# Expert outputs added to residual rows and stored inside the expert rounds, in place of a last combining stage

## The edit

The residual rows h are stored to a DRAM tensor `sums_d` during the merge. Routing marks empty slots with an index beyond the tables, so that an indirect transfer with a bounds check leaves such rows out, and works out by matrix products a gate for each slot and whether a slot holds a token's second expert in order of blocks. VectorE multiplies the hidden rows by the gate in the operation that also multiplies by the up product. In each round GpSimd gathers the block's rows of `sums_d` into `acc`, VectorE adds them to the down product, and three indirect stores write the sum: to `sums_d` where the token has another expert ahead, to the prompt output or to the sample output where it has none. A gather of round p+1 waits for the store to `sums_d` of round p. The copy of the down product by ScalarE, the slot-ordered store, the zero fill of the spare blocks and the stage `combine` are gone. The first expert's rows and down weights are fetched during routing.

```diff
-                pool.memset(zeros, 0.0).then_inc(s_zero, 1)
-                pool.wait_ge(s_zero, 1)
-                pool.wait_ge(s_acc, 2)
-                spare = k.ys[EXPERTS * BLOCK:(EXPERTS + SPARE) * BLOCK].rearrange("(p b) (j n) -> p (b j) n", p=P, n=W)
-                pool.dma_start(spare, zeros.unsqueeze(1).to_broadcast([P, SPARE * (D // W), W])).then_inc(s_spare, 16)
...
+                    sp.wait_ge(s_h, i + 1)
+                    sp.dma_start(dram_rows(k.sums, i), k.h[0:rows_of(i), ORDER[i], :]).then_inc(s_start, 16)
...
+                    dve.tensor_tensor(token_of[:, j], whose[:, j].bitcast(F32), routing(k, "token1").unsqueeze(2).to_broadcast([P, T, B]),
+                                      ALU.mult).then_inc(q_whose, 1)
...
-                dve.tensor_copy(k.order[:], k.ps[:, SUM, 0:E + SPARE])
+                found = k.ps[:, SUM, 0:B]
+                chain.link(dve.tensor_scalar(beyond[:], found, 0.5, float(BEYOND), ALU.is_lt, ALU.mult))
+                dve.scalar_tensor_tensor(out=k.order[:, :, 0], in0=found, scalar=-1.0, in1=beyond[:], op0=ALU.add,
+                                         op1=ALU.add).then_inc(q_order, 1)
+                chain.link(dve.scalar_tensor_tensor(out=base[:], in0=found, scalar=-1.0, in1=beyond[:], op0=ALU.add, op1=ALU.add))
...
+                for j in range(2):
+                    choosing.tt(later[:, j], block_of[:, j], block_of[:, 1 - j], ALU.is_gt)
+                    dve.tensor_tensor(gate_of[:, j, :, 2], whose[:, j].bitcast(F32), later[:, j].unsqueeze(2).to_broadcast([P, T, B]), ALU.mult)
+                    for n, part in enumerate((gate_h, gate_l)):
+                        ins = dve.tensor_tensor(gate_of[:, j, :, n], whose[:, j].bitcast(F32),
+                                                part[:, j].bitcast(F32).unsqueeze(2).to_broadcast([P, T, B]), ALU.mult)
+                    ins.then_inc(q_gate, 1)
+                dve.wait_ge(q_gs, 1)
...
+            @block.sync
+            def _(sp):
+                sp.dma_start(k.w2, io["w_down"][0, 0].rearrange("(p j) n -> p j n", j=DE // P)).then_inc(k.s_w2, 16)
...
+                pool.wait_ge(q_order, 1)
+                pool.tensor_copy(k.x_row[:], k.order[:, 0, 0:1]).then_inc(q_row, 1)
+                pool.wait_ge(q_row, 1)
+                pool.indirect_dma_start(out=k.x, out_offset=None, in_=k.xn,
+                                        in_offset=bass.IndirectOffsetOnAxis(ap=k.x_row[:], axis=0),
+                                        bounds_check=TOKENS - 1, oob_is_err=False).then_inc(k.s_x, 16)
...
+                for j in range(2):
+                    pe.wait_ge(q_gate, j + 1)
+                    for i in range(T):
+                        n = rows_of(i)
+                        mm = pe.matmul(k.ps[:, GATE, 0:3 * B], hot[0:n, j, i, :], gate_of[0:n, j, i].rearrange("p a b -> p (a b)"),
+                                       start=j + i == 0, stop=j == 1 and i == T - 1)
+                mm.then_inc(q_gs, 1)
...
-        def times_up(dve):
-            return dve.tensor_tensor(hid[:], hid[:], k.ps[:, 3, :], ALU.mult)
-        def keep_y(act):
-            return act.copy(y[:], k.ps[:, 5:7, :].rearrange("p b n -> p (b n)"))
+        def times_up(dve, e):
+            gate = k.gate[:, e:e + 1] if isinstance(e, int) else k.gate[:, bass.ds(e, 1)]
+            return dve.scalar_tensor_tensor(out=hid[:], in0=hid[:], scalar=gate, in1=k.ps[:, 3, :], op0=ALU.mult, op1=ALU.mult)
+
+        def add_y(dve):
+            return dve.tensor_tensor(y[:], k.ps[:, 5:7, :].rearrange("p b n -> p (b n)"), acc[:], ALU.add)
+
+        def gather_rows(pool, index, landed):
+            pool.indirect_dma_start(out=x[:], out_offset=None, in_=k.xn, in_offset=bass.IndirectOffsetOnAxis(ap=index, axis=0),
+                                    bounds_check=TOKENS - 1, oob_is_err=False).then_inc(landed, 16)
+
+        def gather_sums(pool, landed):
+            pool.indirect_dma_start(out=acc[:], out_offset=None, in_=k.sums, in_offset=bass.IndirectOffsetOnAxis(ap=s_at[:], axis=0),
+                                    bounds_check=TOKENS - 1, oob_is_err=False).then_inc(landed, 16)
+
+        def scatter_sums(pool, landed):
+            pool.indirect_dma_start(out=k.sums, out_offset=bass.IndirectOffsetOnAxis(ap=y_row[:, 0:1], axis=0), in_=y[:], in_offset=None,
+                                    bounds_check=TOKENS - 1, oob_is_err=False).then_inc(landed, 16)
+
+        def scatter_prompt(pool, landed):
+            pool.indirect_dma_start(out=k.y_rows, out_offset=bass.IndirectOffsetOnAxis(ap=y_row[:, 1:2], axis=0), in_=y[:], in_offset=None,
+                                    bounds_check=SEQ - 1, oob_is_err=False).then_inc(landed, 16)
+
+        def scatter_sample(pool, landed):
+            pool.indirect_dma_start(out=y_sample, out_offset=bass.IndirectOffsetOnAxis(ap=y_row[:, 2:3], axis=0), in_=y[:], in_offset=None,
+                                    bounds_check=NS - 1, oob_is_err=False).then_inc(landed, 16)
 
...
-                def store(p):
-                    sp.wait_ge(s_yk, p + 2)
-                    sp.sem_inc(s_go, 1)
-                    sp.dma_start(one(ys, p), y[:]).then_inc(s_ys, 16)
-                sp.dma_start(w2[:], one(W2, 0)).then_inc(s_w2, 16)
                 load13(1)
                 load13(2)
                 with sp.Fori(1, E - 2) as e:
                     load2(e)
                     load13(e + 2)
-                    store(e - 1)
-                for e in (E - 2, E - 1):
-                    load2(e)
-                    store(e - 1)
-                store(E - 1)
-                sp.wait_ge(s_ys, 16 * (E + 1))
+                load2(E - 2)
+                load2(E - 1)
...
-                with pool.Fori(0, E) as e:
+                pool.sem_inc(s_free, 1)
+                pool.tensor_copy(s_at[:], k.order[:, 0, 0:1])
+                pool.tensor_copy(y_row[:], k.order[:, 0, 1:4]).then_inc(s_y_row, 1)
+                pool.wait_ge(s_y_row, 1)
+                gather_sums(pool, s_acc)
+                for e in (1, 2, 3):
                     pool.wait_ge(s_xt, e + 1)
-                    pool.tensor_copy(row[:], k.order[:, bass.ds(e, 1)]).then_inc(s_row, 1)
-                    pool.wait_ge(s_row, e + 1)
+                    pool.tensor_copy(row[:], k.order[:, e, 0:1]).then_inc(s_row, 1)
+                    pool.wait_ge(s_row, e)
+                    gather_rows(pool, row[:], s_x)
+                pool.wait_ge(s_acc, 16)
+                pool.tensor_copy(s_at[:], k.order[:, 1, 0:1]).then_inc(s_y_row, 1)
+                pool.wait_ge(s_y_row, 2)
+                pool.wait_ge(s_yk, 2)
+                scatter_sums(pool, s_sum)
+                scatter_prompt(pool, s_out)
+                pool.wait_ge(s_sum, 16)
+                gather_sums(pool, s_acc)
+                scatter_sample(pool, s_out)
+                with pool.Fori(4, E) as e:
+                    pool.wait_ge(s_xt, e + 1)
+                    pool.tensor_copy(row[:], k.order[:, bass.ds(e, 1), 0]).then_inc(s_row, 1)
+                    pool.wait_ge(s_row, e)
                     pool.sem_inc(s_gp, 1)
-                    pool.indirect_dma_start(out=x[:], out_offset=None, in_=k.xn,
-                                            in_offset=bass.IndirectOffsetOnAxis(ap=row[:], axis=0)).then_inc(s_x, 16)
+                    gather_rows(pool, row[:], s_x)
+                    pool.wait_ge(s_out, 32 * (e - 3))
+                    pool.wait_ge(s_acc, 16 * (e - 2))
+                    pool.sem_inc(s_free, 1)
+                    pool.tensor_copy(s_at[:], k.order[:, bass.ds(e - 2, 1), 0])
+                    pool.tensor_copy(y_row[:], k.order[:, bass.ds(e - 3, 1), 1:4].rearrange("p a b -> p (a b)")).then_inc(s_y_row, 1)
+                    pool.wait_ge(s_y_row, e - 1)
+                    pool.wait_ge(s_yk, e - 1)
+                    pool.sem_inc(s_gp, 1)
+                    scatter_sums(pool, s_sum)
+                    scatter_prompt(pool, s_out)
+                    pool.wait_ge(s_sum, 16 * (e - 2))
+                    pool.sem_inc(s_gp, 1)
+                    gather_sums(pool, s_acc)
+                    scatter_sample(pool, s_out)
+                for p in (E - 3, E - 2, E - 1):
+                    pool.wait_ge(s_out, 32 * p)
+                    pool.wait_ge(s_acc, 16 * (p + 1))
+                    pool.sem_inc(s_free, 1)
+                    if p < E - 1:
+                        pool.tensor_copy(s_at[:], k.order[:, p + 1, 0:1])
+                    pool.tensor_copy(y_row[:], k.order[:, p, 1:4]).then_inc(s_y_row, 1)
+                    pool.wait_ge(s_y_row, p + 2)
+                    pool.wait_ge(s_yk, p + 2)
+                    scatter_sums(pool, s_sum)
+                    scatter_prompt(pool, s_out)
+                    if p < E - 1:
+                        pool.wait_ge(s_sum, 16 * (p + 1))
+                        gather_sums(pool, s_acc)
+                    scatter_sample(pool, s_out)
```

(85 more changed lines are left out.)

109 lines of the change are left out of this document (34 added, 75 removed).

## The computation

```
x = h + moe(rms_norm(h))              # h: 1024 prompt and 32 sample rows of 1024 f32
g = argmax(xn @ w_rg); top 2 of the 8 experts of group g
gates = softmax(groups)[g] * softmax(top 2)
moe(row) = sum over its 2 experts e of gate_e * (silu(xn @ w1[e]) * (xn @ w3[e])) @ w2[e]
```

## The kernel as it stood

| what | value |
|---|---|
| time, median of 3 (range) | 1903.81 us (1901.78 to 1908.56) |
| span of the profiled execution (its own time is recorded as this span alone) | 1898.6 us |
| mean granted TensorE clock over the span | 0.923 of full |
| busy in 1400 to 1580 us: PE, DVE, ACT, POOL | 180.0, 161.3, 143.1, 35.1 us |
| DMA in the same stretch | 406 GB/s, busy share 1.00 |
| busy in 1850.0 to 1898.6 us: PE, DVE, POOL | 0.1, 23.0, 18.4 us |

### Its profile

How to read it: one execution, slowest core, us unless ns; L and a number is a source line. 1 busy time by engine, 2 the same in 40 slices (tenths; PEclk the granted TensorE clock), 3 DMA queues, 4 the chain that set the end, 5 groups by cost and what they waited for, 6 DMA issues and landing times. The chain is left out here.

```text
span 1898.6 us, 37282 instructions
## 1 busy us (share of the span) xinstructions
PE 1635.4 (86%) x15058; PEld 1277.9 (67%) x15058; DVE 1292.4 (68%) x1743; ACT 855.2 (45%) x1358; POOL 383.0 (20%) x353
## 2 busy tenths in 40 slices
PE   6879899999478889688889699659999999999990
PEld 3647676788357777456656488448888888888870
DVE  6447342044668787679885555678898898898854
ACT  5341302132122323243434554337878787787750
POOL 0002122200213333223333000001121112221203
PEclk8989999999568999899999899869999999999995
DMA  9539599713878999999999624069999999999947
GB/s 339 186 112 359 220 347 375 292 50 127 303 263 336 383 352 419 384 344 365 379 369 382 247 89 157 28 240 358 400 410 410 403 410 405 410 409 406 407 183 285
DMA packets 108656, 585.89 MB, mean 309 GB/s; under 512 B 14673, under 2 KB 20081, under 8 KB 55537
## 3 DMA queue, kind: packets, MB, share of 16 engines
q0 software_dynamic: 46608, 304.43, 42.0%
q1 hardware_dynamic: 61920, 279.59, 37.5%
HBM read 538.00 MB, written 45.97 MB: 308 GB/s over the span
## 5 line engine op out<-in xcount | busy, mean ns | idle before, releaser
L2309 DVE TENSOR_TENSOR e_l<-first_w,first_h 128x1024 fp32r<-128x1024 f32 x256 | 294.7, 1218 | 9.7 <-ACT first_h L2306 7.4
L2306 ACT CAST first_h<-first_w 128x1024 fp32r<-128x1024 f32 x248 | 242.9, 1053 | 43.0 <-DMA first_w<-in_w_gate 28.2
L2268 PE MATMUL ps<-first_h,e_xh 128*128 128x512 f32 x512 | 205.4, 401 | 3.6 <-DVE e_xl L2318 3.6
L2269 PE MATMUL ps<-e_l,e_xh 128*128 128x512 f32 x512 | 203.0, 396 | 0.0
L2270 PE MATMUL ps<-first_h,e_xl 128*128 128x512 f32 x512 | 200.9, 392 | 0.0
L644 PE MATMUL ps<-wh,xh 128*128 128x512 f32 (+1 forms) x432 | 183.8, 426 | 6.2 <-DVE wl L879 6.2
L2387 POOL COPY e_row<-order 128x1 uint32 x32 | 81.0, 2530 | 513.8 <-PE ps L2276 417.3
L645 PE MATMUL ps<-wl,xh 128*128 128x512 f32 (+1 forms) x432 | 174.8, 405 | 0.0
L646 PE MATMUL ps<-wh,xl 128*128 128x512 f32 (+1 forms) x432 | 174.6, 404 | 0.0
L2315 DVE TENSOR_TENSOR e_l<-e_w,e_h 128x1024 fp32r<-128x1024 f32 x128 | 148.2, 1220 | 8.1 <-ACT e_h L2312 8.1
L387 DVE STREAM_TRANSPOSE first_w<-first_w 128x2048 f32<-128x2048 f32 x53 | 121.4, 2298 | 6.5 <-DMA first_w<-in_cache_k,rows 6.3
(11 more groups left out here) (363 smaller groups left out, 3203.6 us busy)
## 6 DMA issues: line engine op xcount, KB each, us to landing
e_w<-in_w_down SPq DMA_DIRECT2D x32, 2048.0 KB, 9.0
first_w<-in_w_up SPq DMA_DIRECT2D x62, 1024.0 KB, 7.9
first_w<-in_w_gate SPq DMA_DIRECT2D x62, 1024.0 KB, 10.9
cat<-in_w_in SPq DMA_DIRECT2D x8, 2048.0 KB, 13.0
ys_d<-e_y SPq DMA_DIRECT2D x32, 512.0 KB, 10.1
ys_d<-cat POOLq DMA_DIRECT2D x1, 8192.0 KB, 32.6
kT<-in_x_prompt SPq DMA_DIRECT2D x8, 512.0 KB, 8.2
first_w<-in_w_out SPq DMA_DIRECT2D x4, 1024.0 KB, 10.5
```

The costliest lines, as they stand in the source:

```text
L2268: pe.matmul(out, high, w_high, start=first, stop=False)
L2269: pe.matmul(out, high, w_low, start=False, stop=False)
L2306: return act.copy(h13[:, :, kk, :], w13[:, :, kk, :])
L2309: return dve.tensor_tensor(l13[:, :, kk, :], w13[:, :, kk, :], h13[:, :, kk, :].bitcast(F32), ALU.subtract)
```

## Forecast, written ahead of the run

TensorE was taken to bound each 18.0 us round, with DMA also full and VectorE next. 1904 - 35 (last stage) - 2 (zero fill) + 5 (routing, later weights) + 8 (VectorE's addition) = 1880 us, range 1862 to 1915.

## Measured

The edit cost 2.7% of the run time.

| | before | after |
|---|---|---|
| time, median of 4 runs each | 1903.18 us | 1957.06 us (1952.04 to 1961.07) |
| ratio after / before, 95% interval | | 1.0272 (1.0253 to 1.0291) |
| span of the profiled execution (its own time after: 1956.15 us) | 1898.6 us | 1954.2 us |
| start to the first round's product of up and gate on VectorE, which marks a round | 1275.9 us | 1288.8 us (+12.9) |
| from there to the same operation of the last round | 556.8 us | 633.5 us (+76.7) |

The three parts add up to the difference of the spans, 55.6 us. The last stage went as hoped, but the rounds grew by 2.73 us each, and over all of them that cost more than twice what the stage gave.

What follows compares the result with a forecast made beforehand.

Steps and rivals of the forecast that it cites:

- The last stage: At the kernel's end: one addition, three issues and a landing replace the old stage; 35 us less.
- this ring: In each expert round: addition 1.3 us, store of the sums about 6, gather about 7; 15 of 18 us, just hidden.
- fewer rows than 128: In each round's store of the sums: issue and landing take about 6 us, with fewer rows than 128.
- VectorE's addition: In each expert round: an added VectorE operation of about 1.2 us, allowed 0.25 us a round, 8 in all.
- The zero fill and the longer routing: Before the rounds: dropping the 8 MB fill saves 2 us; longer routing and later second-expert weights add 5 us.
- The other side: In each round: both transfers take 9.2 us, index copies wait behind VectorE; round 20 us, kernel about 1935 us; slower 0.20.

## Review

### Why the prediction was wrong

The prediction was 1880 us, faster; the kernel took 1957.06 us, 2.7% slower than before.

**The cause.** In each round, one per expert, a chain of indirect transfers runs from one addition to the next: store of the sums, gather of the next block's sums, the sample store behind it in the queue, release of the output tile. It takes 2.0 + 6.8 + 11.9 = 20.7 us, the measured round of 20.74 us, where a round took 18.01 before. In the middle of the rounds VectorE waited 21.9 of 180 us for that release, and the landings of the sample store and of the store of the sums make up 52.3% of the chain of work that ended last (1350 to 1850 us). Over the rounds this costs 76.7 us of span, while the last stage gave back 34.0. The landings are that long beside the stream of weights: in the last round, with no weights left to load, the three stores landed in 2.1, 3.2 and 2.3 us, in the middle of the rounds in 6.3, 5.6 and 9.8 (medians). With an eighth of the down weights and the chain untouched, VectorE's wait for the release was gone, a round took 18.94 us and the kernel 1897.04. With 16 instead of 128 slots in the gather and the three stores, and every issue and wait in place, a round took 18.48 us and the kernel 1880.56.

**The step that failed** is the sum of this ring, "store issued and landed about 6, gather about 7, so 15 of 18 us: just hidden". Its terms, with 1.3 us for the addition, add up to 14.3, not 15. The addition with GpSimd's start took 2.0 us and the store 6.8, each somewhat more. The last link was taken as the gather alone, 7 us, and measured 11.9: VectorE may write the output tile only when all three stores have read it, and the sample store was issued behind the gather. But the forgotten store is not all of it. With the sample store taken out of the rounds, the very links of the prediction took 2.2, 8.4 and 9.4 us, and a round 19.99: store and gather alone were not hidden either. And "fewer rows than 128" was no discount in packets: the indirect transfers made 720 packets a round, of which 199 moved a row. With all rows of the chain skipped, a round still took 19.23 us, 0.75 more than with 16 slots.

**Links don't add up.** Each single repair was worth 0.7 to 0.8 us a round where 2 us or more were expected: without the sample store in the rounds 19.99 us, with it ahead of the gather 20.00, with no wait for the store of the sums 19.93. When one link goes, the transfers come closer together and the remaining landings lengthen: without that wait the sample store took 11.2 us to land instead of 9.8.

**Chain or load.** The five transfers could also slow a round by their mere load on the DMA engines. An estimate from the share of time that these were busy: 0.90 of 20.74 us is 18.7 us of packets a round after the change, 1.00 of 18.01 is 18.0 before. By this estimate the load accounts for some 0.7 of the 2.73 us, and the rest is time in which the DMA engines were not full. No run shows that division directly: where all five transfers stayed, with fewer rows, and VectorE waited for none of them, a round took 19.41 us, but GpSimd still awaited the landings before its next issues, and 40.1% of the chain that ended last was the sample store's landing. A run with the full load and no wait at all is missing.

The Trainium skill, "DMA: Bandwidth & Descriptors", section "Queues, rings and completion order", says that each DMA engine goes round-robin between the queues that have work, a packet at a time. The run with fewer down weights fits that in part: the store of the sums landed in 4.6 us instead of 6.3, but the gather of the experts' rows, last in the queue, in 11.8 instead of 10.0.

**A rival that is not borne out.** VectorE could hold up GpSimd while GpSimd writes the transfers' descriptors. But with fewer down weights VectorE was busier (165.5 against 151.3 of 180 us) and all three stores landed sooner. The Trainium skill, "SBUF — State Buffer", section "SBUF: two separate sides", describes such a lock; no run here shows it as the limit.

**VectorE's addition**, taken as 0.25 us a round, costs at most 0.47: with 16 slots, where the ring has slack and the addition is still there, a round took 18.48 us against 18.01. Whether the addition makes this remainder is not shown; TensorE was busy 178.5 and VectorE 169.1 of 180 us there.

**The last stage**, 35 us less: the part from the last round's product of up and gate to the end shrank by 34.0 us. The size was right, but not by its terms: one addition of 1.2 us, three issues of 1.2 and a landing of 4 to 5 make at most 10 us, and the prediction wrote 13. The measured 13.1 us are the addition, the issues, a last landing of 2.3 us and some 6 us behind it in which no engine is busy. That the two agree is partly luck.

**The zero fill and the longer routing**, together plus 3 us: from the last count of the routing to the first split of weights in the expert stage it took 25.6 us instead of 14.6, so 11.0 more where 10 were expected; in all, the first round's product came 12.9 us later in the profiled execution. Among the ten profiled kernels that have the change, this one and its variants, that point lies between 1276.3 and 1288.8 us, on average 5.9 us later than in the one profile of before. A gain from the zero fill is not seen: TensorE was busy 28.8 instead of 30.2 us between 32 and 66 us, with the DMA share down from 0.97 to 0.45.

**The other side** was named in part: both transfers at 9.2 us and index copies held up behind VectorE, so a round of 20 us and 1935 us. The ring as the limit was right, and its round came close to the measured 20.74, but not by these terms: the store of the sums landed in 6.3 us, the sample store in the last link was not named, and the held-up index copies did not come: they took 0.2 us, where the copy of before mostly took 3.7. A chance of 0.20 for slower was too small.

### What to carry to other kernels

Before a result is passed through DRAM from one round to the next, add up issue and landing of every transfer up to the one that releases the buffer, with landings as the busy stage shows them, and ask for ample slack: a ring reckoned at 15 of 18 us came out at 20.7, and beside a full weight stream part of a link that is taken out comes back as longer landings. An index beyond the table saves the bytes of a row, not its packet; fewer slots save both. A stage of 48 us at the end can be cheaper than the same work spread over rounds whose DMA engines and VectorE are already nearly full.

### What the runs showed of the hardware

A row that the bounds check leaves out still travels as a packet of 4 bytes that takes 9 ns (median): the queue of indirect transfers carried 720 packets a round, 199 of them rows, where before the change it carried 144, 128 of them rows. All DMA bytes of a round fell from 7.31 to 7.07 MB while the round grew by 2.73 us. Landings of indirect transfers in the middle of the rounds took 5.6 to 10.0 us (medians), and stores of 16 slots still took 5.6 to 6.1. With no weights beside them, the last round's stores took 2.1 to 3.2, and the gathers of the old last stage, several of them under way at a time, 4.5 to 8.9. TensorE's mean granted clock in the middle of the rounds fell from 1.00 to 0.96: behind waits of 2.3 and 5.0 us for the expert's rows, products started every 0.43 us and a little later every 0.23, the two levels of 1.2 and 2.4 GHz.
